# A decoder step on eight cores: key pages multiplied and summed per head in one instruction, value pages in eight buffers, two ring slots joined at other items

## The edit

The product of a key page with the query and its sum over each head's 128 columns were two VectorE instructions over 1024 columns; they become eight `tensor_tensor_reduce` of 128 columns, without the wait between them. The 16 key pages are spread over items 17 to 27 instead of 17 to 29, and what follows them (the maximum over the pages, its turn on TensorE, the exponentials) stands one or two items earlier. Value pages are weighed after items 31 to 38 instead of 33 to 40, out of eight buffers instead of four: the four new ones lie in the second half of the prompt's split tokens, free once the last key panel is done, and pages 4 to 7 wait for that alone. The slot over `y_a`, `y_b` (SLOTS + 1) joins the ring at `out` 0 (item 52) instead of `gv` 4 (item 48), and the slot over the GLA state (SLOTS + 3) at `xq` 0 (item 72) instead of `out` 14 (item 68).

```diff
@@ -92,7 +92,7 @@
 XT0, GV0_ = POS["xt", 0], POS["gv", 0]
 ROWS, SHARE = 49, 16
 OUT0, XQ0, MV0, XO0, GU0, DN0 = POS["out", 0], POS["xq", 0], POS["mv", 0], POS["xo", 0], POS["gu", 0], POS["dn", 0]
-KEY_STEPS, VALUE_STEPS = [17 + 13 * j // PAGES for j in range(PAGES)], range(33, 33 + PAGES // 2)
+KEY_STEPS, VALUE_STEPS = [17 + 11 * j // PAGES for j in range(PAGES)], range(31, 31 + PAGES // 2)
 MEM_STEPS = (OUT0, OUT0 + 1, OUT0 + 2, OUT0 + 3)
 
 
@@ -100,9 +100,9 @@
 
 
 
-JOINS = {POS["gv", 4]: (SLOTS + 1, (("yt_ps", 6),)), POS["out", 8]: (SLOTS, (("x_split", 6), ("mem_sq", 2))),
+JOINS = {POS["out", 0]: (SLOTS + 1, (("yt_ps", 6),)), POS["out", 8]: (SLOTS, (("x_split", 6), ("mem_sq", 2))),
          POS["out", 9]: (SLOTS + 2, (("stp_out", 16), ("ogt_ps", 1))), POS["out", 10]: (SLOTS + 4, (("s_dec", GH),)),
-         POS["out", 14]: (SLOTS + 3, (("states_out", 16), ("gla_own", 1))), GU0 + 7: (SLOTS + 5, (("w_used", XO0),)),
+         POS["xq", 0]: (SLOTS + 3, (("states_out", 16), ("gla_own", 1))), GU0 + 7: (SLOTS + 5, (("w_used", XO0),)),
          GU0 + 8: (SLOTS + 6, (("w_used", XO0),)), GU0 + 9: (SLOTS + 7, (("w_used", XO0),)),
          GU0 + 10: (SLOTS + 8, (("cross_o", 1),)), GU0 + 11: (SLOTS + 9, (("cross_o", 1), ("stored", 16 * 3)))}
 
@@ -239,6 +239,7 @@
     xh, xl = tile("xh", X0, C, T, dt=f32r), tile("xl", X0 + C * T * 4, C, T, dt=f32r)
     mh, ml = tile("mh", X0, C, MEM, dt=f32r), tile("ml", X0 + C * T * 4, C, MEM, dt=f32r)
     zf, hid_t = tile("zf", X0, C, H * OWN), tile("hid_t", X0, FB, O)
+    spare_pages = tile("spare_pages", X0 + C * H * OWN * 4, 4, H * P)
 
     KV0 = place(C * T * 4)
     x_raw = tile("x_raw", KV0, C, T)
@@ -404,7 +405,7 @@
 
         def value_buffer(j):
 
-            return late_pages[:, j % 4, :] if j % 4 < 2 else pages[:, j % 4 - 2, :]
+            return late_pages[:, j % 8, :] if j % 8 < 2 else pages[:, j % 8 - 2, :] if j % 8 < 4 else spare_pages[:, j % 8 - 4, :]
 
         def mem_blocks(q):
 
@@ -482,7 +483,11 @@
             def fetch_values(j):
 
                 if j >= 4:
-                    pool.wait_ge(S("vp_used"), j // 2 - 1)
+                    pool.wait_ge(S(f"page_in{j % 4}"), 16 * (PAGES // 4 + j // 4))
+                if j >= 8:
+                    pool.wait_ge(S("vp_used"), j // 2 - 3)
+                elif j >= 4:
+                    pool.wait_ge(S("w_used"), XF0 - 1)
                 elif j < 2:
 
                     pool.wait_ge(S("kp_used"), PAGES)
@@ -704,20 +709,20 @@
                     for h in range(GH):
                         ins = act.activation(s0[:, h, :], s0[:, h, :], copy, scale=dg[:, 2, h:h + 1])
                     ins.then_inc(S("s0_dec"), 1)
-                elif w == 26:
+                elif w == 25:
                     softmax(0)
-                elif w == 32:
+                elif w == 30:
                     act.wait_ge(S("s_sub"), 1)
                     act.activation(prob[:, 0:PAGES, :], s_raw, ACT.Exp)
                     act.activation(w_new, w_new, ACT.Exp).then_inc(S("p_ready"), 1)
-                elif w == 29:
+                elif w == 28:
                     take_fox_weights()
-                elif w in (XF0, XF1):
-                    take_blocks(w - XF0)
                 elif w == 44:
                     act.wait_ge(S("q_ps"), 7)
                     act.wait_ge(S("v_kept"), 2)
                     act.activation(xa[:, 0:H, 0:OWN], bank[2][:, NP_:2 * NP_].rearrange("p (a b) -> p a b", a=H), copy).then_inc(S("fox_own"), 1)
+                if w in (XF0, XF1):
+                    take_blocks(w - XF0)
                 if w in EXP_STEPS:
                     head_decay(EXP_STEPS.index(w))
                 if w in (XT0, XT0 + 1):
@@ -838,9 +843,11 @@
                 if j == 0:
                     dve.wait_ge(S("qb_sb"), 1)
                 dve.wait_ge(S(f"page_in{j % 4}"), 16 * (j // 4 + 1))
-                ch.link(tt(key_buffer(j), key_buffer(j), qb, ALU.mult))
-                dve.tensor_reduce(s_raw[:, j, :], key_buffer(j).rearrange("p (h d) -> p h d", h=H), AX.X, ALU.add
-                                  ).then_inc(S("kp_used"), 1)
+                for h in range(H):
+                    cols = slice(P * h, P * h + P)
+                    ins = dve.tensor_tensor_reduce(key_buffer(j)[:, cols], key_buffer(j)[:, cols], qb[:, cols], 1.0, 0.0, ALU.mult, ALU.add,
+                                                   s_raw[:, j, h:h + 1])
+                ins.then_inc(S("kp_used"), 1)
 
             def softmax_max(k, b, masked):
                 dve.wait_ge(S("sc_ps"), k + 1)
@@ -1000,8 +1007,8 @@
                     dve.wait_ge(S("q_ps"), 2)
                     queries(0)
                     queries(1)
-                elif w in (20, 28):
-                    queries((w - 4) // 8)
+                elif w == 20:
+                    queries(2)
                 elif w == 36:
                     queries(4)
                 if w == 13:
@@ -1039,22 +1046,23 @@
                     for j in range(PAGES):
                         if KEY_STEPS[j] == w:
                             key_page(j)
-                if w == 25:
+                if w == 24:
 
                     softmax_max(0, bank[6], True)
+                elif w == 26:
+                    softmax_sum(0)
                 elif w == 27:
-                    softmax_sum(0)
-                elif w == 29:
-                    fox_weights_low()
                     dve.wait_ge(S("kp_used"), PAGES)
                     tt(sq_in, q_fm[:, 0:H, DEC], kT[:, :, NP_], ALU.mult)
                     ch.link(tt(s_raw, s_raw, tail.rearrange("p h j -> p j h"), ALU.add))
                     dve.tensor_reduce(pm, s_raw.rearrange("p j h -> p h j"), AX.X, ALU.max).then_inc(S("pm"), 1)
-                elif w == 30:
+                    queries(3)
+                elif w == 28:
+                    fox_weights_low()
                     dve.wait_ge(S("pm_ps"), 1)
                     ch.link(dve.tensor_reduce(mrow[0:H, 0:1], bank[7][0:H, 0:P], AX.X, ALU.max))
                     ts(mdiag[0:H, :], ident[0:H, 0:H], mrow[0:H, 0:1], None, ALU.mult).then_inc(S("mdiag"), 1)
-                elif w == 31:
+                elif w == 29:
                     dve.wait_ge(S("mb_ps"), 1)
                     ch.link(dve.tensor_copy(s_new, bank[7][:, 384:384 + H]))
                     ch.link(tt(m_all, bank[7][:, P:P + H], s_new, ALU.max))
@@ -1552,10 +1560,10 @@
                     fox_scores()
                 elif w == 28:
                     turn_probs(0, bank[6])
-                elif w == 30:
                     pe.wait_ge(S("pm"), 1)
+                    pe.wait_ge(S("q_fm"), 4)
                     pe.transpose(bank[7][0:H, 0:P], pm, ident).then_inc(S("pm_ps"), 1)
-                elif w == 31:
+                elif w == 29:
                     pe.wait_ge(S("mdiag"), 1)
                     mm(bank[7][:, 384:384 + H], ones, sq_in, start=True, stop=True)
                     mm(bank[7][:, P:P + H], ones[0:H, :], mdiag[0:H, :], start=True, stop=True).then_inc(S("mb_ps"), 1)
```

## What the kernel has to compute

```python
def fox_sample(q, k_new, v_new, logf_new, k_past, v_past, logf_past):
    ...
    scale = dh ** -0.5
    c_past = jnp.cumsum(logf_past.astype(jnp.float32), axis=1)
    tail = c_past[:, -1:] - c_past
    c_new = jnp.cumsum(logf_new.astype(jnp.float32), axis=1)
    cq = c_new.transpose(0, 2, 1)
    s_past = jnp.einsum('bthd,bshd->bhts', q, k_past, preferred_element_type=jnp.float32) * scale
    s_past = s_past + cq[..., None] + tail.transpose(0, 2, 1)[:, :, None, :]
    ...
    p = jax.nn.softmax(jnp.concatenate([s_past, s_new], axis=-1), axis=-1).astype(v_new.dtype)
    return (jnp.einsum('bhts,bshd->bthd', p[..., :P], v_past)
            + jnp.einsum('bhts,bshd->bthd', p[..., P:], v_new))
...
def reference(...):
    for l in range(DEPTH):
        h = rmsnorm(xp, g_mix[l])
        fq, fk, fv, flogf, gq, gk, gv, gr, glog = mixer_inputs(h, w_in[l], b_forget[l], w_gla_gate[l], b_gla_gate[l])
        o_f = fox_prompt(fq, fk, fv, flogf)
        S_fin, o_g = gla_prompt(gq, gk, gv, glog)
        xp = xp + mixer_output(o_f, o_g, gr, g_gla_head[l], w_out[l], xp.dtype)
        mk, mv = memory_kv(mem_prompt, g_mem[l], w_xk[l], w_xv[l])
        xp = xp + cross_attn(rmsnorm(xp, g_cross[l]), mk, mv, w_xq[l], w_xo[l])
        xp = xp + swiglu(rmsnorm(xp, g_ffn[l]), w_ffn_gate[l], w_ffn_up[l], w_ffn_down[l])
        ...
        h = rmsnorm(xs, g_mix[l])
        fq, fk, fv, flogf, gq, gk, gv, gr, glog = mixer_inputs(h, w_in[l], b_forget[l], w_gla_gate[l], b_gla_gate[l])
        k_past = cache_fox_k[l, page_table].reshape(Bs, past, FOX_HEADS, FOX_HEAD_DIM)
        v_past = cache_fox_v[l, page_table].reshape(Bs, past, FOX_HEADS, FOX_HEAD_DIM)
        f_past = cache_fox_logf[l, page_table].reshape(Bs, past, FOX_HEADS)
        o_f = fox_sample(fq, fk, fv, flogf, k_past, v_past, f_past)
        S_new, o_g = gla_chunk(state_gla[l].astype(jnp.float32), gq, gk, gv, glog)
        xs = xs + mixer_output(o_f, o_g, gr, g_gla_head[l], w_out[l], xs.dtype)
        xs = xs + cross_attn(rmsnorm(xs, g_cross[l]), cache_mem_k[l], cache_mem_v[l], w_xq[l], w_xo[l])
        xs = xs + swiglu(rmsnorm(xs, g_ffn[l]), w_ffn_gate[l], w_ffn_up[l], w_ffn_down[l])
```

## The kernel as it stood

| | |
|---|---|
| time, median of 3 runs | 823.87 us (821.06 to 835.55) |
| the profiled execution: its own time, its span | 821.87 us, 820.1 us (slowest core; the cores span 807.4 to 820.1 us) |
| PE, PEld, DVE, ACT, POOL busy | 603.4, 286.6, 180.7, 137.7, 47.7 us |
| DMA | 253.53 MB, mean 309 GB/s |
| chain that ended last | DMA 58%, PE 33%, DVE 6%, ACT 1%, issue 1% |
| product of one key page (L841), 128x1024 | 1.22 us |
| sum of one key page (L842), 128x1024 to 128x8 | 1.22 us |

### Its profile

How to read it: one execution, slowest core, us unless ns; L and a number is a source line. 1 busy time by engine, 2 the same in 40 slices (tenths; PEclk the granted TensorE clock), 3 DMA queues, 4 the chain that set the end, 5 groups by cost and what they waited for, 6 DMA issues and landing times.

```text
span 820.1 us, 8196 instructions; the slowest of 8 cores (807.4 to 820.1 us)
## 1 busy us (share of the span) xinstructions
PE 603.4 (74%) x3563; PEld 286.6 (35%) x3563; DVE 180.7 (22%) x315; ACT 137.7 (17%) x216; POOL 47.7 (6%) x50
## 2 busy tenths in 40 slices
PE   2989999779759684989998666666666666656672
PEld 0657877675324331657932111111111111111110
DVE  3423586943101141345110000000000000000003
ACT  5312441331002061134220000000000000000002
POOL 1100223121200000000000000000000000000000
PEclk9999989999879996999999999999999999999997
DMA  8899998777962999899999999999999999999980
GB/s 270 291 319 326 328 343 294 282 197 236 316 225 104 320 331 350 315 332 343 333 344 341 328 347 346 334 335 346 344 345 327 344 348 348 328 341 344 345 352 24
DMA packets 38621, 253.53 MB, mean 309 GB/s; under 512 B 4685, under 2 KB 4829, under 8 KB 10486
## 3 DMA queue, kind: packets, MB, share of 16 engines
q1 hardware_dynamic: 32922, 232.79, 83.2%
q0 software_dynamic: 5376, 19.95, 7.5%
q10 hardware_dynamic: 288, 0.27, 0.1%
HBM read 251.72 MB, written 1.28 MB: 309 GB/s over the span
## 4 chain that ended last, share of the span: by engine, by line
DMA 58%; PE 33%; DVE 6%; ACT 1%; issue 1%; SPq 0%; POOL 0%; ACTq 0%; DVEq 0%
DMA raw<-weights_dram 54%; PE bank L1189 5%; PE bank L1219 5%; PE bank L1220 4%; PE bank L1221 4%; PE bank L1198 3%; PE bank L1204 2%; DMA late_pages<-vc_dram,idx 2%; DVE lo L806 2%; DMA pages<-vc_dram,idx 1%; PE bank L1472 1%; DVE s_raw L842 1%; PE bank L1264 1%; ACT whi L541 1%; PE bank L1297 1%
## 5 line engine op out<-in xcount | busy, mean ns | idle before, releaser
L1198 PE MATMUL bank<-raw,xa 128*34 128x512 f32 x704 | 166.1, 598 | 83.9 <-DMA raw<-weights_dram 83.9
L1204 PE MATMUL bank<-raw,hid_t 128*34 128x512 f32 x352 | 84.1, 599 | 46.5 <-DMA raw<-weights_dram 46.5
L1198 PEld LDWEIGHTS bank<-raw,xa 128*34 128x34 f32 x704 | 36.0, 111 | 205.2 <-DMA raw<-weights_dram 144.7
L1219 PE MATMUL bank<-xh,whi 128*128 128x258 f32 x192 | 59.3, 309 | 13.9 <-DVE lo L806 13.9
L1189 PE MATMUL bank<-raw,xa 128*34 128x512 f32 x256 | 63.5, 624 | 0.0
L1152 DVE SCALAR_TENSOR_TENSOR hid<-bank,tk,gate 34x512 f32<-34x512 f32 x11 | 8.3, 752 | 244.7 <-ACT gate L773 244.7
L806 DVE TENSOR_TENSOR lo<-raw,whi 128x2048 fp32r<-128x2048 f32 x22 | 50.3, 2286 | 43.0 <-ACT whi L541 43.0
L1220 PE MATMUL bank<-xl,whi 128*128 128x258 f32 x192 | 57.6, 300 | 0.0
L1221 PE MATMUL bank<-xh,lo 128*128 128x258 f32 x192 | 57.5, 300 | 0.0
L1204 PEld LDWEIGHTS bank<-raw,hid_t 128*34 128x34 f32 x352 | 16.9, 111 | 112.9 <-DMA raw<-weights_dram 85.6
L541 ACT ACTIVATE whi<-raw 128x2048 fp32r<-128x2048 f32 x22 | 41.9, 1911 | 81.1 <-DMA raw<-weights_dram 77.5
(11 more groups left out here) (296 smaller groups left out, 581.0 us busy)
## 6 DMA issues: line engine op xcount, KB each, us to landing
raw<-weights_dram SPq DMA_DIRECT2D x212, 1024.0 KB, 31.7
raw<-x_tm_dram SPq DMA_DIRECT2D x4, 1024.0 KB, 7.3
x_raw<-x_fm_dram SPq DMA_DIRECT2D x4, 516.0 KB, 9.7
cc<-cc_dram SPq DMA_DIRECT2D x1, 1161.0 KB, 11.3
mem_more<-mem_fm_dram POOLq DMA_DIRECT2D x1, 1024.0 KB, 7.0
mem_raw<-mem_fm_dram POOLq DMA_DIRECT2D x1, 1024.0 KB, 11.8
s<-s_dram SPq DMA_DIRECT2D x1, 512.0 KB, 12.7
o_sts_dram<-s POOLq DMA_DIRECT2D x1, 512.0 KB, 10.7
```

The source lines that it names most:

```text
L1198: last = mm(out[HALVES[t], :], xa[:, 2 * i + j, :], raw[:, 512 * b:512 * b + 512], start=i == 0 and j == 0, stop=i == 7 and j == 1)
L1204: last = mm(wide(banks, n), stationary, raws[slot_of(w)][:, 512 * n:512 * n + 512], start=first, stop=final)
L1219: mm(out, whi[:, hs, cols], th[:, b, 0:n], start=b == 0, stop=False)
```

## Measured

The edit saved 2.7% of the run time.

The changed kernel takes 801.86 us (median of 4 runs, 799.47 to 820.45) where the kernel before takes 823.94 us (4 runs, 821.06 to 835.55). The ratio is 0.9734 with a 95% interval of 0.9692 to 0.9775: 22 us less. In some executions of any kernel here one die runs at a lower clock and the time is longer (820.45 and 835.55 us on the two sides here, 817.90 and 823.41 us when the changed kernel ran again); all ratios leave such executions out.

A forecast was written before the change was run, and what follows sets the result against it. The kernel was taken as bound by weight transfers from about 270 us, with earlier DMA idle time to win: 13 + 3 + 5 = 21 us, 824 to 803, then 801 us for the profiled and fastest runs; range 789 to 816.

The forecast's parts named there:

- The value pages: TensorE's stalls of 4.55 and 9.06 us for late value pages: eight buffers take away most of 13.6 us, counted as 13.
- the likelier miss: A smaller gain than forecast, because early value pages take bandwidth from weights; called more likely than the 828 us case.
- The joins: Load queue at item 48, held 19.3 us: items 48 and 49 load behind 42 and 43, filling 5 us of the hole.
- The key pages: VectorE before the prompt's attention: short instructions take 1.6 to 2.0 us a page instead of 2.4; counted as 3 us.
- a new wait of 1 us on the maximum: TensorE's new waits on the earlier maximum over the key pages, 1 us taken off the 3 to 4 us gain.
- The sum: Value pages 13, key pages 3 and joins 5 give 21 us, called close to the idle time there to fill.
- the 14.2 us of one stage: Idle DMA time from 240 to 260 us, at a share of 0.29, named as the largest hole before 270 us.
- The other side: Per-head instructions of 0.35 us or more, TensorE later at items 28 and 29, ring dry: about 828 us.

## Afterwards

### Why the prediction was right

The prediction was that the kernel is bound by its weight transfers after 270 us, that the time to be won is the idle time of the DMA engines ahead of that, and that the change fills 21 us of it. From 824 us that gave 803 us, and 801 us with 2 us more taken off because the profiled and the fastest execution of the kernel before lay that much below its median, which says nothing of the change. The kernel takes 801.86 us, 22 us less than before.

**The main cause.** The DMA engines move the same 253.5 MB and stand idle for less of the time. Between 120 and 360 us they were idle for 34.6 us before the change and are for 11.3 us after it (each stage's length times one less its DMA share, summed, the median of the eight cores): 23 us less, of which 2 us come back as idle time between 360 and 760 us, beside 22 us less in the time. With parts of the change undone the idle time returned with the execution time: with four value buffers again 5 us more idle and 8 us more time, with both ring slots joined at their old items 9 and 9 us, with the key page's product and sum as two instructions 5 and 5 us. With the eight buffers alone on the kernel before it is 8 us less idle and 7 us less time. The three costs add up to 22 us. Each has an interval of 5 to 6 us to either side, so the first two are clear of noise and the third is not. The moved steps were not tried alone. The kernel before with the eight buffers took 817.73 us and the changed kernel with the old key product 808.44 us on the same chip; the two differ by the joins and the moved steps, and the joins are worth 9 us, so a few us at most are left for the moved steps.

**The value pages: right mechanism, too large a term.** It was said that eight buffers take away most of the 13.6 us for which TensorE had stood still for pages that were asked for too late, and 13 us were counted. They were worth 7 to 8 us: 8 us were lost with four buffers again, 7 us gained with eight alone. The 13.6 us were those of the slowest core, which waited longest; the median of the eight was 11.2 us, and it fell to 6.5 us, not to nearly nought. With four buffers again it was 10.9 us, 4 us more; a further 1 to 2 us of the 8 came from TensorE's own work between the start of the prompt's attention and the token items, busy for 63.1 us instead of 61.4 and 62.1 (two executions) at a mean granted clock of 0.93 instead of 0.95. The step that failed was to take the wait as a wait for the request alone. A first guess at the rest was that each fetch of a page still waits until the page four before it has landed (so pages 4 to 7 do not wait for the last key panel alone, as is said with the change). It was tested: with eight pages under way at once the kernel took 802.86 us, as much as the change beside it by the ratio (0.9754 and 0.975), and TensorE's waits were 5.6 us instead of 5.8. From 160 to 200 us of the changed kernel, where most of the pages are fetched, the DMA share is 1.00 to 1.01:

```profile
160.00:180.00 20.00, 18.35 (x148) 17.28 (x148) 8.55 (x39) 8.92 (x23) 8.21 (x8) 1.00 1.01 275
```

Pages and weights share that time, and asking earlier shortened neither wait. That the full DMA engines are what makes the pages late is the reading that fits; no run took load off them there. The prediction had named this as the likelier miss: a smaller gain, since early value pages take bandwidth from weights. The Trainium skill, "DMA: Bandwidth & Descriptors", section "Issuing engines are not separate DMA queues", says that transfers started by any engine end up on the same 16 DMA engines and interleave. By that rule the test had nothing to win in a full stretch, and the trace agrees.

**The joins: right mechanism, half of it overlooked.** Letting items 48 and 49 load behind items 42 and 43 was put at 5 us. With both slots joined at their old items the kernel took 813.26 us, 9 us more. Its trace shows the 19.3 us wait of the load queue that had been seen, and a second of 20.8 us at item 68 for the gated GLA heads, with all later loads behind it and the DMA share at 0.75 from 320 to 340 us on its slowest core (0.89 in the median of the eight). The kernel before had the same wait, and the prediction has no term for it:

```profile
SPq L417 <- DVE xa L1119: 19.5, 1, 19.5
```

Its hole lies behind the 270 us from which the kernel was taken as bound by transfers. How the 9 us divide between the two joins was not tried; of the idle time that came back with them, 6.6 us lie between 120 and 280 us and 2.7 us between 280 and 360 us.

**The key pages: right size of the instruction, other way of paying.** The estimate was 0.2 to 0.25 us for each short instruction and 1.6 to 2.0 us a page. A pair of product and accumulator read starts every 0.21 us, so a page takes 1.7 us instead of 2.4. That was to bring 3 us, by TensorE's wait of 4.67 us before the prompt's attention less a new wait of 1 us on the maximum (3 to 4 us less 1, of which the upper end was taken). The 4.67 us are gone and the new one is 1.2 us, but with the old product put back the kernel took 808.44 us and the wait did not return. Its end belongs to the moved steps: the last key page now stands an item ahead of the low half of the attention weights (`ptl`) and no longer right in front of it. By itself that brought TensorE nothing there: with the old product it began the prompt's attention at 162.9 us, against 163.4 us on the same chip in the kernel before with eight buffers, which still had the wait. The 5 us that the product is worth came in two other ways. VectorE gets sooner to the low halves of the last key panels, for which TensorE waited 4.3 us with the old product and 1.4 to 2.0 us with the new one on the same chip, and TensorE starts the prompt's attention 3.6 us sooner (159.3 against 162.9 us). And the last key page ends 3.7 us sooner (151.8 against 155.5 us), which is when the first value page may be asked for. All of these are medians of the eight cores. The times alone hardly separate this part (0.9795 with 0.973 to 0.9859, against 0.9734 with 0.9692 to 0.9775); the trace's waits do. The Trainium skill, "VectorE: DVE Perf Modes", section "Two Vector instructions with no wait between them", says that an instruction which also writes out its accumulator is two instructions, the main one and an accumulator read. The trace agrees: 128 reads of 83 ns each stand beside 128 products.

**The sum.** 13 + 3 + 5 = 21 us against 8 + 5 + 9 = 22 us. That the total came out within 1 us is in part luck: the terms were off by 5, 2 and 4 us, the first downwards and the other two upwards. The prediction held its sum against the idle time that was there to fill, but it gave only the 14.2 us of one stage, which 21 us exceed; from 120 to 280 us there were 32.8 us (median of the eight cores), so that bound did not fix the total. What was right by more than luck is where the time lies and what takes it: idle DMA engines ahead of a stretch bound by transfers, behind a late TensorE and a held load queue.

**The other side.** The way to a slower kernel, instructions of 0.35 us and a ring that runs dry without the joined slots, did not come about: 0.21 us, and a DMA share of 0.99 or more in every stage from 260 to 360 us.

### What to carry to other kernels

Where a kernel ends bound by its transfers, count the idle time of the DMA engines ahead of that point, stage by stage and over all cores; the time that a change brought here followed what it took off that number to within 3 us, for the whole and for each part. In an in-order load queue, a load that waits for a late piece of work holds back every load behind it: list its long waits one by one, also where the busy line looks full in tenths. And do not count a consumer's wait for data as won by asking earlier when the engines that bring it are already full. Last, read a term from all cores: the slowest one waited 14.1 us for value pages where the median waited 11.2.

### What was not expected of the hardware

At a full DMA share the rate was not always the same. On the slowest core of the changed kernel it was 275 and 288 GB/s at a share of 1.01 and 1.00 (160 to 200 us), with value pages under way, against 347 GB/s when weights were most of the traffic:

```profile
280.00:300.00 20.00, 12.54 (x72) 3.92 (x68) 2.33 (x7) 2.19 (x4) 0.56 (x1) 0.84 1.01 347
```

The gathered pages alone do not cost it. Key pages are gathered in the same way, and while they are under way the same core moves as much as with weights:

```profile
100.00:120.00 20.00, 20.00 (x122) 16.30 (x119) 14.87 (x99) 7.49 (x7) 4.73 (x5) 0.83 1.00 331
120.00:140.00 20.00, 18.76 (x135) 13.67 (x134) 14.59 (x79) 3.79 (x3) 7.49 (x5) 1.00 0.99 338
```

On six of the other seven cores the stage of 180 to 200 us, with five or six value pages asked for, has 319 to 338 GB/s too. The stage of 160 to 180 us is low on all eight (218 to 293 GB/s at a share of 0.96 to 1.04), and in it two small stores are under way, of 136 KB and 1.1 KB. That they cost the rate is a guess that no run tested.

Eight short VectorE instructions, each with its accumulator read, over 128 columns beat two long ones over 1024: a pair every 0.21 us makes 1.7 us against 2.4.
